# Attention steps joined into rounds, the first attention placed behind its last projection unit

## The edit

Steps are joined into rounds of at most 4 blocks of keys: query blocks 0 and 2 of one head and branch share a round, and so do the blocks 1 of the two branches (in the second attention, of two head pairs). The first attention's 48 steps become 32 rounds, the second's 16 become 10. A round is scored, transposed, copied and mixed as one; maxima, exponentials and weighing stay one per block. Round t first transposes t-2, then scores t, then mixes t-3; before, the scores stood first and the lags were 3 and 4. VectorE copies one head of every two-headed round, and it forms a round's coefficients directly behind its own maxima, where a step's stood behind the next step's maxima. No round of the first attention stands between products: all 32 follow the last of the 8 units. The second attention's rounds stand between products, in 13 places.

```diff
+def diff_rounds(head):
+    return [[("diff", head, 0, 3)], [("diff", head, 0, 0), ("diff", head, 0, 2)], [("diff", head, 0, 1)]]
+def nsa_rounds(head):
+    return [[("nsa", head, 1, 3)], [("nsa", head, 2, 3)], [("nsa", head, 1, 0), ("nsa", head, 1, 2)],
+            [("nsa", head, 2, 0), ("nsa", head, 2, 2)], [("nsa", head, 1, 1), ("nsa", head, 2, 1)]]
...
-A_WEAVE = [(3, 5, 6, 7)] + [(1, 3, 4, 6, 7)] * 3 + [(1, 2, 3, 5, 6, 7)] * 3 + [(1, 3, 4, 6, 7)]
+A_WEAVE = [()] * len(A_WOVEN)
+A_LEFT = sum(map(len, A_WEAVE))
-PAIR_TURN, PAIR_MIX = 3, 4
-COPIED_BY_ACT = (0, 1)
+ROUND_TURN, ROUND_MIX = 2, 3
...
-FOX_STEPS = [(c, i) for c in range(4) for i in reversed(range(NB))]
-WEAVE = [(3, 7)] * 3 + [(2, 5, 7)] + [(3, 7)] * 4 + [(2, 5, 7)]
+FOX_ROUNDS = [r for c in (0, 2) for r in ([(c, 3)], [(c, 0), (c, 2)], [(c + 1, 3)], [(c + 1, 0), (c + 1, 2)], [(c, 1), (c + 1, 1)])]
+WEAVE = [(3, 7)] * 4 + [(5,)] * 5
...
             # TensorE
+            def pair_round(t, low_start):
+                if 0 <= t - ROUND_TURN < len(A_ROUNDS):
+                    pair_turn(t - ROUND_TURN)
+                if t < len(A_ROUNDS):
+                    pair_scores(t)
+                if 0 <= t - ROUND_MIX < len(A_ROUNDS):
+                    pair_mix(t - ROUND_MIX, low_start)
...
-                for t in range(A_LEFT, len(STEPS) + 1):
-                    pair_step(t, low_start)
+                for t in range(A_LEFT, len(A_ROUNDS) + 1):
+                    pair_round(t, low_start)
...
             # ScalarE
-                    if STEPS[r][0] == "nsa" and STEPS[r][3] in COPIED_BY_ACT:
-                        copy(t_ring[:, r % 2, :, 0:w], psum[:, 4:6, 0:w]).then_inc(pair_copied_act, 1)
-                    else:
-                        copy(t_ring[:, r % 2, 0, 0:w], psum[:, 4, 0:w]).then_inc(pair_copied_act, 1)
+                    copy(t_ring[:, r % 2, 0, 0:w], psum[:, 4, 0:w]).then_inc(pair_copied_act, 1)
...
             # VectorE, in this order in round t
+                r = t - ROUND_TURN
+                if 0 <= r < len(A_ROUNDS) and A_ROUNDS[r][0][0] == "nsa":
...
                     v.tensor_copy(t_ring[:, r % 2, 1, 0:w], psum[:, 5, 0:w]).then_inc(pair_copied_dve, 1)
+                if t < len(A_ROUNDS):
...
+                    for k, (step, off) in enumerate(zip(steps, places(steps))):
+                        c, w = step_col(t, k), (step[3] + 1) * P
+                        for m in range(2):
+                            v.tensor_tensor_reduce(e_ring[:, m, t % 4, off:off + w], psum[:, 2 + m, off:off + w], later[:, S - w:S], 1.0, -NEG,
+                                                   ALU.add, ALU.min, accum_out=neg_max[:, c + m:c + m + 1]).then_inc(pair_maxed, 1)
...
+                if t < len(A_ROUNDS):
+                    pair_coef(t)
```

More of the change, by code:

```diff
@@ new lines, with places @@
+SET_BEGINS = {key: min(r for r, steps in enumerate(A_ROUNDS) if steps[0][:2] == key) for key in MIX_BANK}
+SET_ENDS = sorted((max(r for r, steps in enumerate(A_ROUNDS) if steps[0][:2] == key),) + key for key in MIX_BANK)
+A_WEAVE = [()] * len(A_WOVEN)
+A_WOVEN_ROUNDS = [[sum(map(len, A_WEAVE[:j])) + k for k in range(len(A_WEAVE[j]))] for j in range(len(A_WOVEN))]
+A_LEFT = sum(map(len, A_WEAVE))
+ROUND_TURN, ROUND_MIX = 2, 3
+def places(steps):
+    return [sum(step[-1] + 1 for step in steps[:k]) * P for k in range(len(steps))]
@@ new lines, in width, with steps_upto, round_col, step_col @@
+def width(steps):
+    return sum(step[-1] + 1 for step in steps) * P
+def steps_upto(rounds, r):
+    return sum(map(len, rounds[:r]))
+def round_col(r):
+    kind, head, b, i = A_ROUNDS[r][0]
+    if kind == "diff":
+        return 16 * 4 + 8 * head + 2 * i
+    return 16 * head + 2 * steps_upto(nsa_rounds(head), nsa_rounds(head).index(A_ROUNDS[r]))
+def step_col(r, k):
+    return round_col(r) + (2 * k if A_ROUNDS[r][0][0] == "nsa" else 2 * (A_ROUNDS[r][k][3] - A_ROUNDS[r][0][3]))
+def combined_by_dve(r):
+    return A_ROUNDS[r][0][0] == "diff" and A_ROUNDS[r][0][3] == NB - 1
@@ L158, in done_before @@
 def done_before(kind, head):
-    place = next(j for j, end in enumerate(SET_ENDS) if end[1:] == (kind, head))
-    earlier = [end for end in SET_ENDS[:place] if MIX_BANK[end[1:]] == MIX_BANK[kind, head]]
+    earlier = [end for end in SET_ENDS if MIX_BANK[end[1:]] == MIX_BANK[kind, head] and end[0] < SET_BEGINS[kind, head]]
     return earlier[-1][1:] if earlier else None
 def copies_by_dve(upto):
-    return sum(step[0] == "nsa" and step[3] not in COPIED_BY_ACT for step in STEPS[:upto])
-FOX_STEPS = [(c, i) for c in range(4) for i in reversed(range(NB))]
@@ L169 @@
-FOX_BY_ACT = (0, 1)
-WEAVE = [(3, 7)] * 3 + [(2, 5, 7)] + [(3, 7)] * 4 + [(2, 5, 7)]
-WOVEN_STEPS = [[sum(map(len, WEAVE[:j])) + k for k in range(len(WEAVE[j]))] for j in range(len(WOVEN))]
+    return sum(steps[0][0] == "nsa" for steps in A_ROUNDS[:upto])
+FOX_ROUNDS = [r for c in (0, 2) for r in ([(c, 3)], [(c, 0), (c, 2)], [(c + 1, 3)], [(c + 1, 0), (c + 1, 2)], [(c, 1), (c + 1, 1)])]
+FOX_ENDS = (4, 9)
+WEAVE = [(3, 7)] * 4 + [(5,)] * 5
+WOVEN_ROUNDS = [[sum(map(len, WEAVE[:j])) + k for k in range(len(WEAVE[j]))] for j in range(len(WOVEN))]
@@ L493, in weigh_fox, with weigh_pairs @@
-            def weigh_fox(steps):
-                for t in steps:
-                    if t >= len(FOX_STEPS):
-                        continue
[L498 to L501, removed]
+            def weigh_pairs(rounds):
+                for r in rounds:
+                    steps = A_ROUNDS[r]
+                    if combined_by_dve(r):
+                        continue
+                    pool.wait_ge(coef_ready, r + 1)
+                    for k, (step, off) in enumerate(zip(steps, places(steps))):
+                        part, c, w = slice(off, off + (step[3] + 1) * P), step_col(r, k), (step[3] + 1) * P
+                        if step[0] == "diff":
+                            nc.gpsimd.tensor_scalar(e_ring[:, 1, r % 4, part], e_ring[:, 1, r % 4, part], coef[:, c:c + 1],
+                                                    None, ALU.mult).then_inc(second_weighed, 1)
+                            n.take("second_weighed")
+                        else:
+                            ins = nc.gpsimd.tensor_tensor(e_ring[:, :, r % 4, part], e_ring[:, :, r % 4, part],
+                                                          coef[:, c:c + 2].unsqueeze(2).to_broadcast([P, 2, w]), ALU.mult)
+                    if steps[0][0] == "diff":
+                        pool.wait_ge(second_weighed, n.now("second_weighed"))
+                        w = width(steps)
+                        ins = nc.gpsimd.tensor_tensor(e_ring[:, 0, r % 4, 0:w], e_ring[:, 0, r % 4, 0:w], e_ring[:, 1, r % 4, 0:w], ALU.add)
+                    ins.then_inc(weighed, 1)
@@ new lines, in weigh_fox @@
+            def weigh_fox(rounds):
+                for r in rounds:
+                    if r >= len(FOX_ROUNDS):
+                        continue
+                    steps = FOX_ROUNDS[r]
+                    pool.wait_ge(fox_coef, r + 1)
+                    for k, (step, off) in enumerate(zip(steps, places(steps))):
+                        part, c, w = slice(off, off + (step[1] + 1) * P), 2 * (steps_upto(FOX_ROUNDS, r) + k), (step[1] + 1) * P
+                        ins = nc.gpsimd.tensor_tensor(e_fox[:, :, r % 4, part], e_fox[:, :, r % 4, part],
+                                                      inv_sum_b[:, c:c + 2].unsqueeze(2).to_broadcast([P, 2, w]), ALU.mult)
+                    ins.then_inc(fox_weighed, 1)
@@ L507, in _ @@
                     first = A_UNITS - len(A_WOVEN) + SLOTS
[L508 to L511, removed]
+                    after = [list(r) for r in A_WOVEN_ROUNDS[1:]] + [list(range(A_LEFT, len(A_ROUNDS)))]
+                    cuts[0:0] = [(first, lambda: weigh_pairs(A_WOVEN_ROUNDS[0]))] \
+                        + [(first + j + 1, lambda rounds=rounds: weigh_pairs(rounds)) for j, rounds in enumerate(after)]
                 if u == NORMS_AT[1]:
                     first = u + len(B_ORDER) - len(WOVEN) + SLOTS
-                    rest = [WOVEN_STEPS[j][-1:] + (WOVEN_STEPS[j + 1][:-1] if j + 1 < len(WOVEN) else []) for j in range(len(WOVEN))]
-                    cuts[1:1] = [(first, lambda: weigh_fox(WOVEN_STEPS[0][:-1]))] \
-                        + [(first + j + 1, lambda steps=steps: weigh_fox(steps)) for j, steps in enumerate(rest)]
+                    cuts[1:1] = [(first + j, lambda rounds=rounds: weigh_fox(rounds)) for j, rounds in enumerate(WOVEN_ROUNDS)]
                 if u == CONFORMER_AT:
@@ new lines, in pair_turn @@
+            def pair_turn(r):
+                steps = A_ROUNDS[r]
+                if combined_by_dve(r):
+                    pe.wait_ge(combined, sum(combined_by_dve(q) for q in range(r + 1)))
+                else:
+                    pe.wait_ge(weighed, sum(not combined_by_dve(q) for q in range(r + 1)))
+                if r:
+                    copied(r)
```

(220 more changed lines are left out.)

244 lines of the change are left out of this document (75 added, 169 removed).

## The program it belongs to

```python
def hybrid_mixer(h, ...):                        # the first attention
    proj = h @ w_in
    ...                                          # 4 differential heads, 8 sparse heads
    o_diff = diff_attention(dq, dk, dv, lam)     # (softmax(q1 k1) - lam softmax(q2 k2)) v
    o_diff = rms_norm(o_diff, diff_subln) * (1.0 - lam_init)
    o_nsa = nsa_attention(nq, ...)               # gated sum of compressed, selected, window branch
    return concatenate([o_diff, o_nsa], axis=-1) @ w_out

def forgetting_attention(q, k, v, log_f):        # the second attention, 8 heads
    ...
    for start in range(0, seq, BLOCK_Q):         # 128 queries at a time, causal
        s = einsum("bqhd,bkhd->bhqk", q[:, start:end], k[:, :end]) * scale
        p = softmax(where(mask, s + bias, -inf), axis=-1)
        outs.append(einsum("bhqk,bkhd->bqhd", p, v[:, :end]))
```

## Baseline

| | before |
|---|---|
| median of 3 runs | 1925.96 us |
| profiled execution, its own time | 1925.33 us |
| span of its trace | 1923.5 us |
| PE (TensorE matmul) busy | 1882.1 us, 98% |
| DVE (VectorE) busy | 814.2 us, 42% |
| ACT (ScalarE) busy | 437.0 us, 23% |
| POOL (GpSimd) busy | 1238.6 us, 64% |
| granted TensorE clock, mean | 0.988 |

### One profiled run, no edit

One profiled execution on the slowest core, in us unless ns is written; L12 is line 12 of the kernel. 1 busy time (PEld: TensorE's weight loads), 2 busy tenths in 40 slices (PEclk: granted clock), 3 DMA queues, 4 the chain that ended last, 5 costly groups with the idle time before them and its releaser, 6 DMA issues.

```text
span 1923.5 us, 25700 instructions
## 1 busy us (share of the span) xinstructions
PE 1882.1 (98%) x9410; PEld 1510.2 (79%) x9410; DVE 814.2 (42%) x1397; ACT 437.0 (23%) x902; POOL 1238.6 (64%) x747
## 2 busy tenths in 40 slices
PE   8999999999999999999999999999999999999997
PEld 6776668888888898766878888889787888888886
DVE  5266563643332035154543334004993464334103
ACT  3335672311110022032311111003334331111000
POOL 7964655866666658563786667556657586666662
PEclk9999999999999999999999999999999999999998
DMA  5430102223233214211233333221323223333311
GB/s 206 121 92 30 34 23 77 84 91 98 88 117 106 82 55 144 87 56 44 77 110 94 91 98 116 95 84 50 108 73 99 77 88 90 96 98 108 106 61 44
DMA packets 44879, 168.29 MB, mean 87 GB/s; under 512 B 4984, under 2 KB 7288, under 8 KB 44672
## 3 DMA queue, kind: packets, MB, share of 16 engines
q1 hardware_dynamic: 44496, 164.56, 27.5%
q10 hardware_dynamic: 304, 2.64, 0.4%
HBM read 165.07 MB, written 2.11 MB: 87 GB/s over the span
## 4 chain that ended last, share of the span: by engine, by line
PE 88%; POOL 4%; DVE 4%; issue 2%; ACT 0%; DMA 0%; POOLq 0%; SPq 0%; DVEq 0%
PE psum L554 27%; PE psum L555 26%; PE psum L556 26%; POOL w_lo L443 2%; PE psum L747 2%; PE psum L760 1%; DVE h_lo L1484 1%; DVE tmp L1526 1%; POOL w_hi L440 1%; PE psum L783 1%; PE psum L604 1%; PE psum L851 1%; PE psum L872 1%; POOL x L464 1%; PE psum L612 1%
## 5 line engine op out<-in xcount | busy, mean ns | idle before, releaser
L443 POOL TENSOR_TENSOR w_lo<-raw,w_hi 128x1024 fp32r<-128x1024 f32 (+1 forms) x286 | 748.4, 2617 | 23.8
L554 PE MATMUL psum<-h_hi,w_hi 128*128 128x512 f32 (+1 forms) x1744 | 669.3, 384 | 15.9 <-POOL w_lo L443 9.6
L555 PE MATMUL psum<-h_lo,w_hi 128*128 128x512 f32 (+1 forms) x1744 | 658.3, 377 | 0.0
L556 PE MATMUL psum<-h_hi,w_lo 128*128 128x512 f32 (+1 forms) x1744 | 658.0, 377 | 0.0
L440 POOL TENSOR_SCALAR w_hi<-raw 128x1024 fp32r<-128x1024 f32 (+1 forms) x286 | 322.2, 1127 | 472.5 <-PE psum L556 448.5
L554 PEld LDWEIGHTS psum<-h_hi,w_hi 128*128 128x128 f32 x1744 | 328.6, 188 | 93.6 <-issue 20.8
L556 PEld LDWEIGHTS psum<-h_hi,w_lo 128*128 128x128 f32 x1744 | 327.8, 188 | 67.9
L555 PEld LDWEIGHTS psum<-h_lo,w_hi 128*128 128x128 f32 x1744 | 328.3, 188 | 63.8 <-issue 0.2
L554 PE MATMUL psum<-g_hi,w_hi 128*128 128x512 f32 (+1 forms) x594 | 219.3, 369 | 0.0
L555 PE MATMUL psum<-g_lo,w_hi 128*128 128x512 f32 (+1 forms) x594 | 218.8, 368 | 0.0
L556 PE MATMUL psum<-g_hi,w_lo 128*128 128x512 f32 (+1 forms) x594 | 218.7, 368 | 0.0
(11 more groups left out here) (281 smaller groups left out, 1912.3 us busy)
## 6 DMA issues: line engine op xcount, KB each, us to landing
raw<-in_wide SPq DMA_DIRECT2D x239, 512.0 KB, 3.6
raw<-in_down SPq DMA_DIRECT2D x48, 704.0 KB, 4.0
decay<-decay_rows ACTq DMA_DIRECT2D x1, 2048.0 KB, 7.8
out<-x SPq DMA_DIRECT2D x16, 128.0 KB, 1.7
x<-in_xt SPq DMA_DIRECT2D x3, 512.0 KB, 6.9
x<-in_xt ACTq DMA_DIRECT2D x1, 512.0 KB, 4.5
angles<-in_angles SPq DMA_DIRECT2D x1, 512.0 KB, 10.3
cols<-in_cols SPq DMA_DIRECT2D x1, 221.0 KB, 4.3
```

The source lines that it names most:

```text
L443: nc.gpsimd.tensor_tensor(w_lo[:, slot, 0:w], raw[:, j % RAW, 0:w], w_hi[:, slot, 0:w].bitcast(F32), ALU.subtract).then_inc(units_split, 1)
L554: pe.matmul(out_ap, lhs[0], rhs[0], start=first, stop=False)
L555: pe.matmul(out_ap, lhs[0], rhs[1], start=False, stop=False)
L556: return pe.matmul(out_ap, lhs[1], rhs[0], start=False, stop=last)
```

## Forecast, written ahead of the run

TensorE was taken to bound the kernel, busy for 98% of the span. Between estimates of 15 and 28 us more it took 22, with at most 1 us gained in the second attention: 1947 us, between 1931 and 1973.

## Measured

New time over old: 1.0111, so slower.

The kernel after the change takes 1946.47 us (median of 4 runs, 1945.0 to 1947.98), before it 1925.7 us (4 runs, 1925.32 to 1926.47): 20.8 us slower, a ratio of 1.0111 with a 95% interval of 1.0097 to 1.0125.

What follows compares the result with a forecast made beforehand.

Steps and rivals of the forecast that it cites:

- two estimates of 15 and 28 us: First attention, pace of rounds behind the units: 15 us more from the last steps, 28 from the chain; 22 taken.
- Taken out of the products, the rounds have nothing to cover them.: First attention: products fill the steps' waits; without them the rounds follow at the pace of their own chain.
- The chain: 8.5 us for two rounds, 4.3 each, 138 us for all.: First attention, scores to the scores of the round after next: 86, 44 and 8 us make 138, 28 us more.
- The other estimate, 1.04 us a block from the last steps, 15 us more.: First attention: last steps, nearly alone, passed 15 blocks in 15.6 us; at that pace 125 us, 15 more than now.
- The bounds of the stretch.: First attention before the change: from about 128 to 282 us, 154 us, 44 of it products of the 8 units.
- The second attention, a gain of 1 us.: Second attention: stays covered by products, with no more than 1 us gained.
- The clock as the upper half of the range.: TensorE's granted clock, 0.86 in one stretch, may fall more often once rounds wait alone: upper half of the range.
- Wide rounds keep TensorE full: First attention, strongest opposite way: steps' idle time drops, stretch some 6 us shorter, 1919 us; faster by over 0.2%: 0.12.

## Looking back

### Why the prediction was right, and which step of it was not

**The outcome.** Forecast were 1947 us, a loss of 21 us, within 1931 to 1973, and 82% for slower. Measured were 1946.47 us, a loss of 20.8 us. The direction and the size came out because the chain in the sum was counted over two rounds, which is the right mechanism; the words around it named the place as the cause, and that is only half of it. That the number came within 1 us is luck: it lies between two estimates of 15 and 28 us, and errors in the chain, the bounds and the second attention, shown below, offset each other.

**Main cause.** In the first attention the change transposes a round two rounds after its scores, where steps had three, and puts nothing between the rounds. Two rounds hold about 6.2 us of TensorE's own work (3.1 us a round), less than the row of scores, maximum, two or four exponentials, coefficients, GpSimd's weighing and transposes: 7.0 us for a round of one step of four blocks (195.12 to 202.11 us in the trace), 8.9 us for the differential round with the 3 us wait (213.96 to 222.81), whose weighing takes 3.1 us instead of 1.9. So TensorE waited 23.9 us for the weighing, against 1.9 us before. With the lag alone lengthened to three rounds, everything else as in the change, the kernel took 1926.9 us and that wait 1.2 us; with the lag left short and the weighing cut to one column per block it took 1926.25 us and the wait 3.7 us.

**"Taken out of the products, the rounds have nothing to cover them."** This step failed as a general statement. Here cover is worth much only to a lag that is too short: with lags of 2 and 3 the rounds took 1931.5 us between the products and 1946.5 us behind them; with lags of 3 and 4 they took 1927.3 and 1926.9 us. The old steps, which have lags of 3 and 4, lost only 4.4 us when they were all put behind the units (1930.1 us). What the place does cost is one wait of 4.8 us at the first scores, for a VectorE that is still at the last unit; with the rounds behind the units and the long lag it is there too, but the rounds woven with that lag are no faster.

**The chain: 8.5 us for two rounds, 4.3 each, 138 us for all.** Right in mechanism, with a slip: its terms (0.7, twice 0.9, 0.5, 1.9 and about 3 us) add up to 7.9 us and not 8.5. At 4.0 us for each of the 20 two-headed rounds the total is 131 us, not 138, and the loss 21 us, not 28. In the trace the same row took 7.0 us, and the rounds took 134.3 us from the first scores to the output projection. Between 190.00 and 212.94 us the transposes of six two-headed rounds started 3.8 us apart on average; the differential rounds of blocks 0 and 2, with two multiplications and an addition on GpSimd (1.84 and 1.27 us), had the longest waits for the weighing, about 3.0 us each and 11.8 of the 23.9 us together.

**The other estimate, 1.04 us a block from the last steps, 15 us more.** Those steps have a lag of three, so they could tell nothing of rounds with two. For steps alone it was roughly right about the pace: 118.3 us for 120 blocks, 0.99 us a block. Weighing the two estimates into 22 us was a compromise between two different lags, and not an argument.

**The bounds of the stretch.** I took 128 to 282 us, 154 us; by its products it is 125.63 to 284.44 us, 158.8 us. The 8 units alone I put at 44 us; they took 46.1 us (122.52 to 168.63). With these bounds the 28 us that the chain gave become about 25, and the 21 us of its own terms about 18; the stretch grew by 21.6 us.

**The second attention, a gain of 1 us.** It went the other way. The part from the first output projection to the second took 1.8 us more. Joining the last blocks of two head pairs into one round makes both pairs' outputs come due together, and TensorE waits once, for 3.9 us, until VectorE has split them (the timeline of TensorE after):

```profile
871.76 1.14 PE L901 MATMUL psum<-k_fox,q_fox 64*128 64x128 f32 x8
876.82 1.23 PE L915 MATMUL psum<-t_fox,v_fox 128*64 128x128 f32 x16 [3.92 <-DVE fox_parts L1805]
```

The four other kernels with this second attention in rounds show the same 3.9 us, and the kernel with its steps does not; that it is the cause of the 1.8 us was not tested by itself.

**What the sum left out.** The first product of the units came 3.1 us earlier than before. The diff also reorders VectorE's rotary embeddings ahead of them; in the four other kernels with that order it came 0.4 to 1.8 us earlier. So part of the 3.1 us is variation, and how much the order gives was not isolated.

**The clock as the upper half of the range.** Right in kind, small in size. Behind some of the waits the granted clock was at 1.2 GHz: the scores behind the wait that ended at 222.00 us took 2.08 us instead of 1.13. The Trainium skill, "TensorE: Matmul & The Clock Gate", Part 1, names these two levels and says that the gate follows how busy the engine has been recently. The trace agrees, with 0.93 over the rounds where TensorE was busy for 76% and 0.95 where a longer lag kept it busy for 85%. What the clock cost is read from the kernel with the weighing cut to one column, which has the same TensorE instructions: from the first product of the units to the output projection TensorE was busy for 142.3 us at a mean clock of 0.98, in the kernel after for 147.9 us at 0.95. These 5.6 us are roughly a quarter of the 20 us that the cut gave back; the clock made the loss bigger, it did not start it.

**"Wide rounds keep TensorE full", the way to 1919 us.** No variant got there. Even with three rounds of lag TensorE waited 15.9 us for VectorE's maxima and copies, and the rounds, widened and alone, only drew level with the steps between products (a stretch of 159.2 against 158.8 us).

### What to carry to other kernels

Lag and width of a software pipeline are one quantity: the time between producing and using a tile is lag times the bottleneck engine's own work per round, and when rounds get wider and fewer it has to be checked again whether that time still holds the whole chain. Work woven between the rounds hides a lag that is too short, so before moving it away, compare the chain with the rounds alone; here one more round of lag was worth 19.6 us and, with it, the place nothing that shows. Two cells of a two-by-two table (form, place) can't tell which factor acts: it took the other two, and then a longer lag and a cut of the suspected link, each alone, to see it.

### What the runs showed of the hardware

TensorE's granted clock can be low for a while behind a wait of a few microseconds: in the kernel after, the stretch from 220 to 230 us, with a wait of 2.96 us that ended at 222.00, had a mean of 0.83, and the four matmuls of a score took 2.08 us there, 1.13 us elsewhere. That wait so cost more than its 3 us. It is not so behind every wait: behind the one of 2.05 us that ended at 230.80 the scores took 1.14 us. I had not expected the clock to be a quarter of the loss.
